# Running sums of the state space loop: one small transposed product and a picking product per head, with the y products alternated and the decays moved ahead

### What is the reference?

```python
def ssd_mixer(z, xbc, dt_raw, ...):
    ...
    adt = (dt * a).reshape(bsz, nc, q, g, r).transpose(0, 3, 4, 1, 2)
    a_cs = jnp.cumsum(adt, axis=-1)                 # running sums per head and chunk
    decay = jnp.exp(segsum(adt))                    # exp(a_cs[l] - a_cs[s]) for s <= l
    cb = jnp.einsum('bclgn,bcsgn->bgcls', cc, bc)
    y_diag = jnp.einsum('bgcls,bgrcls,bcsgrp->bclgrp', cb, decay, xdt)
    ...
    y_off = jnp.einsum('bclgn,cbgrpn,bgrcl->bclgrp', cc, prev, jnp.exp(a_cs))
    y = y_diag + y_off + x32 * d_skip...
```

### Which lines change?

The running sums of all heads are made once, as rows: `adt` of a chunk, padded to 64 columns that hold the 16 heads twice, is the stationary operand, and the triangle moves. VectorE rounds the rows to float32r in partitions 0 to 31 and stores the remainders in partitions 32 to 63. `rb` then takes one product per head, in float32r and with 64 rows: a column of `adt_pick` that has a one at partition h and at 32 + h, broadcast, times the rows of both chunks. The `y` products of the two heads alternate, and `decays(n)` stands ahead of the high part of the weight tile instead of behind it.

```diff
+    k.adt_wide = region(20016, NCH, 64)
+    k.adt_pick = nc.alloc_sbuf_tensor_at("adt_pick", [P, 16], F32R, offset=arena_at + 4 * 20160)[0:64]
+    k.adt_rows = nc.alloc_sbuf_tensor_at("adt_rows", [P, T], F32R, offset=arena_at + 4 * 20192)[0:64]
...
             mm(k.bank[1][:, 32:64], k.ones[:], c.adt, start=True, stop=True).then_inc(s["dt_mm"], 1)
+            for ch in range(NCH):
+                last = mm(k.bank[0][0:64, ch * P:(ch + 1) * P], k.adt_wide[:, ch, :], k.tri[:], start=True, stop=True)
+            last.then_inc(s["rows_mm"], 1)
...
     def rb(n):
-        if n == 1:
+        if n == 0:
+            pe.wait_ge(s["rows_made"], 1)
+        elif n == 1:
             pe.wait_ge(s["st_ev"], 1)
-        elif n >= 2:
+        else:
             pe.wait_ge(s["e_exp"], n - 1)
         for i in range(2):
             h = 2 * n + i
-            for ch in range(NCH):
-                last = mm(k.bank[n % 2][:, i * T + ch * P:i * T + (ch + 1) * P],
-                          c.adt[:, ch * 16 + h:ch * 16 + h + 1].to_broadcast([P, P]), k.tri[:],
-                          start=True, stop=True)
+            last = mm(k.bank[n % 2][:, i * T:(i + 1) * T], k.adt_pick[:, h:h + 1].to_broadcast([64, P]), k.adt_rows,
+                      start=True, stop=True)
         last.then_inc(s["rb_mm"], 1)
...
         pe.wait_ge(s["mt"], n + 1)
+        of_head = lambda x, i: x[:, (2 * n + i) * 64:(2 * n + i) * 64 + 64]
         for i in range(2):
-            h, q = 2 * n + i, 64 * i
-            mm(y[q:q + 64, 0:P], k.xdt[:, 0, h * 64:h * 64 + 64], k.mt[:, n % 2, i, 0:P], start=True, stop=True)
-            mm(y[q:q + 64, P:T], k.xdt[:, 1, h * 64:h * 64 + 64], k.mt[:, n % 2, i, P:T], start=True, stop=False)
-            if i == 0:
-                pe.wait_ge(s["ce"], n + 1)
-            last = mm(y[q:q + 64, P:T], k.state[:, h * 64:h * 64 + 64], k.ce[:, n % 2, i, :], start=False, stop=True)
+            mm(y[64 * i:64 * i + 64, 0:P], of_head(k.xdt[:, 0, :], i), k.mt[:, n % 2, i, 0:P], start=True, stop=True)
+        for i in range(2):
+            mm(y[64 * i:64 * i + 64, P:T], of_head(k.xdt[:, 1, :], i), k.mt[:, n % 2, i, P:T], start=True, stop=False)
+        pe.wait_ge(s["ce"], n + 1)
+        for i in range(2):
+            last = mm(y[64 * i:64 * i + 64, P:T], of_head(k.state, i), k.ce[:, n % 2, i, :], start=False, stop=True)
         last.then_inc(s["y_mm"], 1)
...
+    st.do(nv.memset(k.adt_wide, 0.0))
+    st.settle()
+    st.do(nv.tensor_copy(k.adt_wide.rearrange("p c (d h) -> p c d h", d=2)[:, :, :, 0:16],
+                         c.adt.rearrange("p (c h) -> p c h", c=NCH).unsqueeze(2).to_broadcast([P, NCH, 2, 16])))
+    st.do(nv.tensor_tensor(k.adt_pick, k.ident[0:64, 0:16], k.ident[0:64, 32:48], ALU.add))
...
+    v.wait_ge(s["rows_mm"], 1)
+    st.do(nv.tensor_copy(k.adt_rows, k.bank[0][0:64, 0:T]))
+    st.settle()
+    nv.tensor_tensor(k.adt_rows[32:64], k.bank[0][32:64, 0:T], k.adt_rows[32:64].bitcast(F32),
+                     ALU.subtract).then_inc(s["rows_made"], 1)
...
     for n in range(1, SSD_HEADS // 2):
+        decays(n)
         scalar_segment(k, act, "xb", None, n - 1, n)
-        decays(n)
```

More of the change, by code:

```diff
@@ L233 @@
     "x_in x_half consts_in late_in lru_w_in step_v step_a sq rms_mm rms_sqrt hi_ready lo_ready tiles_used evacuated "
-    "act_out op_ready zeroed taps ssd_silu conv_done dt_mm dt_scaled sp_z sp_act dt_made "
+    "act_out op_ready zeroed taps ssd_silu conv_done dt_mm dt_scaled sp_z sp_act dt_made rows_mm rows_made "
     "xs_tr xs_ev b_tr b_ev cb_mm cbm xdec st_mm st_ev rb_mm e_exp ex_exp mt ce y_mm y_ev "
```

### What does the profiler show before the change?

The page is one execution under the profiler, slowest core; times in us unless marked ns, Lnnn a source line. Parts: engine busy times, 40 slices in busy tenths (PEclk is TensorE's granted clock), DMA queues, the critical chain, the costliest instruction groups (busy, mean ns, idle before and its releaser), DMA issues.

```text
span 1221.3 us, 25615 instructions
## 1 busy us (share of the span) xinstructions
PE 1178.7 (97%) x10822; PEld 1107.1 (91%) x10822; DVE 562.6 (46%) x969; ACT 630.1 (52%) x1010; POOL 895.9 (73%) x689
## 2 busy tenths in 40 slices
PE   6999999999999999999999999999899999999998
PEld 6999989899998889998899999899889987999997
DVE  2543457733553312222643333646886535332334
ACT  5675563745843644444744444779233325544444
POOL 5988644696788799998699999589330024999994
PEclk9999999999999999999999999999999999999999
DMA  7655424454565666556465665645300024665663
GB/s 251 184 171 178 131 89 123 143 184 140 178 219 175 203 185 187 186 187 189 153 186 184 187 188 188 211 147 165 112 3 3 4 72 136 188 184 186 187 189 104
DMA packets 53537, 191.80 MB, mean 157 GB/s; under 512 B 6192, under 2 KB 7344, under 8 KB 53040
## 3 DMA queue, kind: packets, MB, share of 16 engines
q1 hardware_dynamic: 50256, 181.95, 47.9%
q10 hardware_dynamic: 3168, 8.22, 1.9%
HBM read 189.10 MB, written 1.05 MB: 156 GB/s over the span
## 4 chain that ended last, share of the span: by engine, by line
PE 84%; DVE 7%; ACT 5%; DMA 2%; issue 1%; POOL 0%; DVEq 0%; ACTq 0%
PE product L510 17%; PE product L511 17%; PE product L512 17%; PE bank L576 7%; PE bank L578 7%; PE bank L577 6%; PE bank L1064 3%; PE product L1064 3%; ACT weight_hi L2242 1%; DVE arena L1529 1%; PE product L1013 1%; DMA raw_ring<-in_w_in 1%; PE bank L615 1%; PE bank L510 1%; DVE arena L1525 1%
## 5 line engine op out<-in xcount | busy, mean ns | idle before, releaser
L487 POOL TENSOR_TENSOR weight_lo<-raw_ring,weight_hi 128x512 fp32r<-128x512 f32 x684 | 890.8, 1334 | 309.4 <-ACT weight_hi L2242 277.8
L2242 ACT ACTIVATE weight_hi<-raw_ring 128x1024 fp32r<-128x1024 f32 x338 | 356.8, 1060 | 406.7 <-DMA raw_ring<-in_ffn_gu 109.1
L510 PE MATMUL product<-operand_B_hi,weight_hi 128*128 128x256 f32 x1104 | 311.6, 282 | 1.7 <-POOL weight_lo L487 1.6
L511 PE MATMUL product<-operand_B_lo,weight_hi 128*128 128x256 f32 x1104 | 311.1, 282 | 0.0
L512 PE MATMUL product<-operand_B_hi,weight_lo 128*128 128x256 f32 x1104 | 310.7, 281 | 0.0
L510 PE MATMUL product<-operand_A_hi,weight_hi 128*128 128x256 f32 x840 | 243.4, 290 | 15.3 <-DVE weight_lo L1391 11.1
L512 PE MATMUL product<-operand_A_hi,weight_lo 128*128 128x256 f32 x840 | 238.7, 284 | 0.0
L511 PE MATMUL product<-operand_A_lo,weight_hi 128*128 128x256 f32 x840 | 238.4, 284 | 0.0
L510 PEld LDWEIGHTS product<-operand_B_hi,weight_hi 128*128 128x128 f32 x1104 | 207.9, 188 | 4.8 <-POOL weight_lo L487 2.1
L511 PEld LDWEIGHTS product<-operand_B_lo,weight_hi 128*128 128x128 f32 x1104 | 207.7, 188 | 3.0
L512 PEld LDWEIGHTS product<-operand_B_hi,weight_lo 128*128 128x128 f32 x1104 | 207.8, 188 | 0.0
(11 more groups left out here) (359 smaller groups left out, 1452.0 us busy)
## 6 DMA issues: line engine op xcount, KB each, us to landing
raw_ring<-in_w_in SPq DMA_DIRECT2D x107, 512.0 KB, 3.6
raw_ring<-in_ffn_gu SPq DMA_DIRECT2D x88, 512.0 KB, 3.6
raw_ring<-in_ffn_down SPq DMA_DIRECT2D x44, 512.0 KB, 3.6
raw_ring<-in_w_mlp_up SPq DMA_DIRECT2D x32, 512.0 KB, 3.6
raw_ring<-in_w_mlp_down SPq DMA_DIRECT2D x32, 512.0 KB, 3.6
raw_ring<-in_w_out SPq DMA_DIRECT2D x16, 512.0 KB, 3.5
raw_ring<-in_w_branch_c SPq DMA_DIRECT2D x8, 512.0 KB, 3.6
raw_ring<-in_w_branch_a SPq DMA_DIRECT2D x8, 512.0 KB, 3.6
```

The source lines that it names most:

```text
L487: last = k.nc.gpsimd.tensor_tensor(k.wlo[:, slot, part], k.raw[:, slot, part], k.whi[:, slot, part].bitcast(F32), ALU.subtract)
L510: mm(ps, w_hi, op.hi[:, b, :], start=b == 0, stop=False)
L511: mm(ps, w_hi, op.lo[:, b, :], start=False, stop=False)
L2242: k.nc.scalar.activation(k.whi[:, slot, 0:w], k.raw[:, slot, 0:w], ACT.Copy).then_inc(k.s["hi_ready"], 1)
```

### How fast was the old version?

| what | before |
|---|---|
| median of 3 runs | 1226.28 us (1222.9 to 1227.47) |
| the profiled execution, its own time | 1223.33 us |
| its span in the profile | 1221.3 us |
| PE busy | 1178.7 us, 97% of the span |
| PE weight loads busy | 1107.1 us, 91% |
| DVE / ACT / POOL busy | 46% / 52% / 73% |
| share of PE in the chain that ended last | 84% |
| mean granted clock of PE | 0.996 |

### What was expected?

The prediction took PE to bound the stretch where the change acts. It summed 4.7 - 0.45 + 1.2 + 1.0 + 0.8 us to about 8 us, and forecast 1218.3 us, between 1213.5 and 1222.5 us.

### Faster or slower?

The kernel needs nearly the same time, 0.35% less.

The changed kernel takes 1221.51 us, median of 20 executions (1218.04 to 1226.15); the kernel before, timed beside it, 1226.17 us (20 executions). The ratio is 0.9965 with a 95% interval of 0.9954 to 0.9976, so the change gains 2.9 to 5.6 us. Measured again later it took 1220.98 us against 1226.92 us: 0.9950 (0.9935 to 0.9965). It is faster in both, by half a percent or less.

The account below looks back on a forecast made before the run.

Parts of the forecast that it names:

- The likeliest case: Whole kernel: faster by over 0.5%, chance 0.66, against 0.29 for within 0.5% and 0.05 for slower.
- The spreading at 0.30 us a pair: `rb` in the loop: two products replace eight records of 0.89 us; eight pairs give back 4.7 us.
- The row products at 0.45 us: Making the rows: costs PE about 0.45 us once, as four records of the old kind.
- The alternation at 0.15 us a pair: `y` products in the loop: the two heads' halves, already partly overlapping, save 0.15 us a pair, 1.2 us in all.
- The forecast round of about 4.2 us: One loop round: 4.2 us instead of 5.00 us, still PE's, as ScalarE and VectorE have under 4 us per pair.
- The wait ahead of the last pair: PE before pair 7's products: waits 2.3 us; decays ahead of the high part shorten this by about 1 us.
- 5.9 us: Ahead of the last pair: time after 169.88 us until PE would be free, at 175.95 us.
- The clock: Behind the last pair's wait: clock of 0.84 may rise; about 1.6 us lost there, half counted, 0.8 us.
- The way to the other side: Loop: `y` waits for `mt` every pair, clock falls, longer VectorE chain delays tiles; near 1229 us; slower has chance 0.05.

### Why was the prediction right, and where its sizes were off?

**The main cause of the gain is PE's time per head pair.** The prediction said that PE bounds the loop, so what leaves PE comes off the end. A round of the loop, one weight tile with the work of one head pair, fell from 5.00 to 4.27 us. From the first spreading of the sums in the loop to the products of the last pair the kernel needs 28.53 us instead of 34.34 us: 5.8 us less, of which 3.4 us are the spreading for seven pairs, 1.8 us seven pairs' `y` products, and 0.5 us a shorter wait of PE ahead of the last pair. The work for the rows ahead of the loop takes back 0.65 us (27.62 us instead of 26.97 us from the product of the triangle to that first spreading; 0.90 us in a second execution). That leaves 5.2 us, beside gains of 4.66 us and 5.94 us in two measurements.

The three parts were taken out one at a time: without the rows that path is 4.1 us longer, without the alternation 2.5 us, without the decays' new place 1.6 us. 0.7 us of each of the first two, and all of the third, is a longer wait ahead of the last pair, so the three do not add up. The medians confirm the parts only roughly: 1224.35 us without the rows (ratio to before 0.9974, interval 0.9959 to 0.9988), 1225.63 us without the alternation (0.9979 to 1.0005), 1224.59 us without the decays' move (0.9974 to 1.0002). An estimate from all the executions whose mean clock is known, a straight line with one slope for the mean granted clock and one level for each kernel, gives these gains over the kernel before: 4.4 us for the whole change, 2.0 us without the rows, 1.8 us without the alternation, 2.9 us without the decays' move and 0.1 us for that move alone, each give or take 0.7 to 0.9 us.

**The time lay in the range, but nearer its upper end, and the gain was smaller than the forecast 8 us.** The terms as the prediction wrote them, 4.7 - 0.45 + 1.2 + 1.0 + 0.8 us, make 7.25 us and not 8: the time by its own sum would have been 1219.0 us. The likeliest case, faster by over 0.5%, did not come: the gain was 0.35% in the first measurement and at the edge in the second (0.50%). Step by step:

- *The spreading at 0.30 us a pair, 4.7 us in all.* Right in its mechanism, mis-sized. It took 0.43 us. The prediction allowed about 0.05 us for the turn to 64 rows and back. With the same products on all 128 rows, the other half filled with zeros, they took 0.23 us: the turn costs 0.20 us a pair. The Trainium skill, "TensorEngine Tiling (Array Packing)", Key Properties, states that changing the tiling mode drains TensorE; this pair of runs agrees, with 0.43 us beside 0.23 us.
- *The row products at 0.45 us.* They take 0.58 us on PE, and the kernel reaches the loop 0.65 us later although the first pair's spreading already saves 0.46 us of that. So the term was about 1.1 us. 0.7 us of it lies at the row products (4.00 us instead of 3.29 us from the product of the triangle to the transposes behind the next tile); where the rest arises was not isolated. Spreading and rows together were to give 4.25 us and gave about 2.8 us (3.4 less 0.65).
- *The alternation at 0.15 us a pair, 1.2 us.* Under-sized: 0.26 us, 2.1 us for eight pairs. The Trainium skill, "TensorEngine Tiling (Array Packing)", Key Properties, states that different tiles work in parallel, and the trace agrees: two heads' twelve records take 0.81 us when they alternate and 1.07 us head by head. The forecast round of about 4.2 us was met (4.27 us) by luck: the spreading missed by 0.13 us one way and the alternation by 0.11 us the other.
- *The wait ahead of the last pair, 1.0 us shorter.* It was 2.3 us before, as the prediction worked out (its "5.9 us" on the way there add up to 6.07 us; its 175.95 us are right), and went to 1.8 us. The step that failed is VectorE's price. Moving the decays ahead of the weight tile's high part lets ScalarE finish early, but VectorE's two instructions ahead of the last pair, `ce` and `mt`, still cost 2.1 us together, as before: the low part that GpSimd makes at that time now falls on `mt` (1.68 us instead of 0.61) and no longer on `ce` (0.42 us instead of 1.45). In the kernel with 128 rows, where neither was lengthened (0.41 and 0.61 us), the wait was 0.7 us. With the decays' move alone, the wait stayed at 2.4 us and the kernel gained nothing (1227.34 us, ratio 1.0001). Without it, in the otherwise changed kernel, PE waits 3.35 us for the landing of a tile. So the move protects the gain of the other two parts rather than adding one of its own.
- *The clock, half of 1.6 us.* Behind that wait PE kept its full clock in both profiles of the changed kernel, and tile 7, the weight tile behind the last pair, took 3.0 us instead of 4.6 us. The column sums behind it took 6.9 us in both kernels, so they had lost nothing before. But in the kernel without the decays' move the wait was longest (3.35 us) and the clock stayed full too, while after waits of 2.3 to 2.5 us it fell to 1.2 GHz in four kernels' profiles. What the dip costs there on average can't be settled by one profile each.
- *The end.* At the mean that VectorE makes of PE's column sums (190.86 us before, 183.42 us after) the profile after is 7.4 us ahead, and at the end 4.6 us. Eight profiles do not show that the rest of the program pays the gain back: the stretch from there to the end takes 1030.4 to 1038.0 us, in no clear order with how early it starts. The two profiles compared here have 1030.4 and 1033.3 us; the later one shows, among other things, a longer dip between 870 and 890 us (0.74 and 0.92, against 0.83 in one window before) and one weight tile that landed in 6.70 instead of 5.98 us.
- *The way to the other side* (`y` waits for `mt` in every pair) did not happen: with one part undone at a time the round is 4.54 or 4.74 us, just the sum of PE's own work, so PE still sets it. But little is left: VectorE's busy time went from 3.0 to 3.9 us a round, in a round of 4.27 us, though it has no new work in the loop.

### What carries over to other kernels?

Where one engine bounds a loop, price each part of its round from starts in the trace, and add the turn of TensorE's array: a product that needs only 64 rows may be cheaper on 128 rows with zeros than with a turn there and back (here 0.23 us for two of them instead of 0.43 us). Moving work earlier on an engine off the path can push the next one into a collision, so look at what will run beside it. And compare executions by a path inside the profile where single times spread more than the effect.

### What did the runs show of the hardware?

VectorE's products of two operands in SBUF collided with GpSimd more in the changed kernel. From the groups of instructions between 140 and 180 us of the kernel after (L1529 is `mt`, L1519 the gating of `y`, L1526 `ce`; line, engine, operation, shapes, count; busy us, mean ns; idle before):

```profile
L1529 DVE TENSOR_TENSOR arena<-arena 128x512 f32<-128x512 f32 x8 | 11.9, 1491 | 0.1
...
L1519 DVE TENSOR_TENSOR arena<-arena 128x256 f32<-128x256 f32 x8 | 7.3, 915 | 0.3
...
L1526 DVE TENSOR_TENSOR arena<-arena 128x256 f32<-128x256 f32 x8 | 4.9, 609 | 1.8 <-ACT arena L2390 1.8
```

Before, the same eight `mt` took 803 ns each, the gating of `y` 425 ns and the `ce` 1185 ns: the collision moved from `ce` to the other two, and the three together went from 19.3 to 24.1 us. The Trainium skill, "SBUF — State Buffer", Who interferes with whom, states that a VectorE instruction with two SBUF inputs contends with a GpSimd instruction that reads SBUF, and that the order of issue decides which of them blocks. The traces agree: ahead of the last pair `mt` took 1.68 us beside GpSimd and 0.61 us behind its end. Where both began at the same moment, in the kernel with 128 rows, `mt` took 0.61 us and GpSimd's two halves 3.26 us instead of 2.49 us.

A turn of TensorE's array from 128 rows to 64 and back cost about 0.20 us, once per stay: two products took 0.43 us at 64 rows and 0.23 us at 128, four in a row 0.66 and 0.47 us.

The granted clock varies by execution at places that no change touched, and the time with it: 0.989 and 0.997 are the mean clocks of two executions of one kernel that took 1230.87 and 1223.11 us. So 7.8 us lie between executions of one program, more than the whole change is worth.
